# Moving the last pooling group behind a set of scores, and low parts between VectorE and GpSimd, in a decoder step

## The edit

- The low part of unit 8, the first query unit, is made by VectorE behind the clamp of the second head, no longer by GpSimd.
- The product that adds up the flags stands ahead of the third query unit (10), no longer ahead of the second (9).
- VectorE copies the keys of the six short rows right behind the last head's keys, no longer behind the pair sums. GpSimd's next work waits for this copy.
- VectorE makes the low parts of units 10 and 11 ahead of the pair sums and between their second and third level, no longer behind them all.
- TensorE takes the scores of set 6 (the seventh set, counted from 0) ahead of the fourth pooling input, no longer behind it; VectorE multiplies the queries for set 7 ahead of taking that pooling input.

```diff
--- before.py
+++ after.py
@@ -336,8 +336,6 @@
 
 
         def low_on_dve(u):
-            if u == U_Q:
-                return False
             if u < U_G or U_UP <= u < U_UP + 2:
                 return True
             return u % 2 == 0 and u not in (U_G, U_UP + 2)
@@ -379,7 +377,7 @@
 
 
         STAT_STEP = 1
-        FLAG_AT = 1
+        FLAG_AT = 2
         B_F, B_V, B_STAT, B_TOTAL = (0, 1, 2, 3), (4, 5, 6, 7), 7, 4
         B_Q, B_G = (0, 1, 2, 3), (4, 5, 6, 7)
         B_KHIST, B_SHIST, B_FEW = (2, 3), 2, 3
@@ -753,8 +751,8 @@
             level_products(5)
             turned(2)
             increments(1)
+            level_products(6)
             pool_inputs(3)
-            level_products(6)
             turned(3)
             increments(2)
             level_products(7)
@@ -1403,6 +1401,7 @@
 
             clamp(0)
             clamp(1)
+            lo(8)
             log_gate(0)
             clamp(2)
             log_gate(1)
@@ -1418,16 +1417,21 @@
             hist_products(1)
             lo(9)
             key_gate(3)
+            dve.wait_ge(k_ready, HEADS)
+            v.tensor_copy(k_few[:, :, :], keys[:, :, OLD:HIST]).then_inc(few_out, 1)
             dve.wait_ge(f_sum, HEADS)
             hist_products(2)
             hist_products(3)
             own.settle()
             v.tensor_scalar(flag[:, :].unsqueeze(2), gate_decay[:, :, 0:1], 0.0, None, ALU.is_gt).then_inc(flag_ready, 1)
             own.mark(v.tensor_copy(few0, log_f[:, :, OLD:HIST]))
+            lo(10)
             own.settle()
             for l in range(1, LEVELS):
                 if l > 1:
                     dve.wait_ge(tree_ready, l - 1)
+                if l == 3:
+                    lo(11)
                 left, right = pairs(own_sums(l - 1))
                 v.tensor_tensor(own_sums(l).unsqueeze(3), left, right, ALU.add).then_inc(tree_ready, 1)
             dve.wait_ge(tree_ready, LEVELS - 1)
@@ -1437,8 +1441,6 @@
                                      few0.rearrange("p h (n t) -> p h n t", t=2)[:, :, :, 1:2], ALU.add))
             own.settle()
             v.tensor_tensor(few2, few1[:, :, 0:1], few1[:, :, 1:2], ALU.add).then_inc(tree_ready, 1)
-            dve.wait_ge(k_ready, HEADS)
-            v.tensor_copy(k_few[:, :, :], keys[:, :, OLD:HIST]).then_inc(few_out, 1)
 
             def reach_keys(l):
 
@@ -1464,8 +1466,6 @@
                 v.tensor_tensor(u[:, 4:20], near[:, 0:N_OLD], r[:, 0:N_OLD], ALU.mult)
                 v.tensor_tensor(u[:, 20:WIN], near[:, 20:WIN], r[:, 20:WIN], ALU.mult).then_inc(u_taken, 1)
 
-            lo(10)
-            lo(11)
             dve.wait_ge(total_done, 1)
             own.mark(v.tensor_reduce(hsum[0:1, 0, 0:1], ps[0:1, B_TOTAL, 0:HEADS], mybir.AxisListType.X, ALU.max))
             own.settle()
@@ -1598,9 +1598,9 @@
             reach_query(4)
             pick(5)
             states(1)
+            reach_query(5)
             take_u(3)
             lo(22)
-            reach_query(5)
             pick(6)
             states(2)
             reach_query(6)
@@ -1741,8 +1741,6 @@
                 own.mark(instruction)
                 own.settle()
 
-            pool.wait_ge(f_scaled, 1)
-            lo(U_Q)
             pool.wait_ge(few_out, 1)
             few_of = lambda t: t.rearrange("p h (n t) -> p h n t", t=2)
             (k_l, k_r), (k1_l, k1_r) = ((few_of(t)[:, :, :, 0:1], few_of(t)[:, :, :, 1:2]) for t in (k_few[:, :, :], k1_few))
```

## What the kernel has to compute

```python
h = rmsnorm(x, n1)
z = h @ w_in                                   # pooling input u | q | f | i | gate, 512 columns each
y_pool = pool_mix(z[..., :512], ...)           # four groups of 128, windows 2, 4, 8, 16
q = silu(q) * 128 ** -0.5                      # four heads of 128
log_f = logaddexp(log(lb), log1p(-lb) + log_sigmoid(f))
k = (1 - lb) * sigmoid(-f)
# per head, with G the running sum of log_f:
A[t, s] = sum_d q[t, d] * k[s, d] * exp(G[t, d] - G[s, d])      # s <= t
o = A @ v + (q * exp(G)) @ S
x = x + concat(y_pool, norm(o) * silu(gate)) @ w_out
x = x + conv_ffn(rmsnorm(x, n2))               # 2816 wide
```

## The kernel as it stood

| what | value |
|---|---|
| time, median of 3 runs | 356.22 us (355.74 to 358.71) |
| the profiled execution's own time | 356.06 us |
| its span, slowest core | 354.2 us (cores: 350.5 to 354.2) |
| TensorE (PE) busy | 335.0 us, 95% |
| VectorE (DVE) busy | 246.3 us, 70% |
| GpSimd (POOL) busy | 220.4 us, 62% |
| ScalarE (ACT) busy | 189.1 us, 53% |
| mean granted TensorE clock of the cores | 0.988 to 0.993 of full speed |
| chain of waits | PE 80%, DVE 12%, ACT 3%, issue 2%, DMA 1%, POOL 1% |

### One profiled run, no edit

The page is one execution under the profiler, slowest core; times in us unless marked ns, Lnnn a source line. Parts: engine busy times, 40 slices in busy tenths (PEclk is TensorE's granted clock), DMA queues, the critical chain, the costliest instruction groups (busy, mean ns, idle before and its releaser), DMA issues.

```text
span 354.2 us, 6481 instructions; the slowest of 8 cores (350.5 to 354.2 us)
## 1 busy us (share of the span) xinstructions
PE 335.0 (95%) x2566; PEld 324.3 (92%) x2566; DVE 246.3 (70%) x358; ACT 189.1 (53%) x299; POOL 220.4 (62%) x210
## 2 busy tenths in 40 slices
PE   3999997999999999999999999999999999999980
PEld 2997887999999899999899999999999999999970
DVE  3697889884879685878789898887878665132105
ACT  4782796476422445844665655556465556444310
POOL 1002002983999265696899999999899767446302
PEclk9999999999999999999999999999999999999997
DMA  7982932643316045555455555555555555555003
GB/s 201 302 277 71 266 145 71 199 127 114 118 62 65 4 133 198 177 168 187 153 179 179 182 179 176 181 186 175 186 171 190 175 186 178 188 176 191 28 2 126
DMA packets 19231, 55.53 MB, mean 157 GB/s; under 512 B 3958, under 2 KB 5622, under 8 KB 19196
## 3 DMA queue, kind: packets, MB, share of 16 engines
q1 hardware_dynamic: 17312, 54.63, 48.8%
q10 hardware_dynamic: 1884, 0.43, 0.7%
HBM read 53.34 MB, written 1.70 MB: 155 GB/s over the span
## 4 chain that ended last, share of the span: by engine, by line
PE 80%; DVE 12%; ACT 3%; issue 2%; DMA 1%; POOL 1%; SPq 0%; DVEq 0%; ACTq 0%
PE ps L498 80%; DVE w_both L371 1%; DMA w_raw<-in_weights 1%; DVE gate_decay L1376 1%; DVE conv L1665 1%; DVE tree L1393 1%; DVE x L1690 1%; DVE tree L1391 1%; POOL act_f L1849 1%; DVE tree L1229 1%; DVE rstd L1233 1%; DVE tree L1382 1%; DVE tree L1432 1%; DVE gate_decay L1401 1%; ACT conv L1161 1%
## 5 line engine op out<-in xcount | busy, mean ns | idle before, releaser
L498 PE MATMUL ps<-h_hi,w_both 128*128 128x262 f32 (+1 forms) x896 | 165.6, 286 | 1.5 <-DVE w_both L371 1.5
L498 PEld LDWEIGHTS ps<-h_hi,w_both 128*128 128x128 f32 x896 | 138.8, 189 | 2.1 <-issue 1.9
L371 POOL TENSOR_TENSOR w_both<-w_raw,w_both 128x1024 fp32r<-128x1024 f32 x43 | 108.2, 2521 | 49.6 <-DVE keys L1372 31.6
L498 PE MATMUL ps<-h_lo,w_both 128*128 128x262 f32 (+1 forms) x448 | 127.4, 284 | 0.0
L354 ACT CAST w_both<-w_raw 128x1024 fp32r<-128x1024 f32 x86 | 88.7, 1039 | 18.5 <-DMA w_raw<-in_weights 18.3
L498 PEld LDWEIGHTS ps<-h_lo,w_both 128*128 128x128 f32 x448 | 85.1, 190 | 0.0
L371 DVE TENSOR_TENSOR w_both<-w_raw,w_both 128x1024 fp32r<-128x1024 f32 x43 | 62.5, 1456 | 30.8 <-ACT w_both L354 30.8
L498 PE MATMUL ps<-act_hi,w_both 128*128 128x262 f32 x352 | 64.4, 284 | 0.0
L498 PEld LDWEIGHTS ps<-act_hi,w_both 128*128 128x128 f32 x352 | 54.6, 189 | 0.0
L498 PE MATMUL ps<-act_lo,w_both 128*128 128x262 f32 x176 | 50.0, 284 | 0.0
L1665 DVE SCALAR_TENSOR_TENSOR conv<-ext,vec,conv 128x262 f32<-128x262 f32 x22 | 29.3, 1331 | 17.9 <-ACT conv L1161 17.9
(11 more groups left out here) (209 smaller groups left out, 482.1 us busy)
## 6 DMA issues: line engine op xcount, KB each, us to landing
w_raw<-in_weights SPq DMA_DIRECT2D x92, 512.0 KB, 3.4
x<-in_x_win SPq DMA_DIRECT2D x1, 1048.0 KB, 12.0
w_raw<-in_weights SPq DMA_DIRECT2D x4, 256.0 KB, 5.8
x_raw<-in_x_win SPq DMA_DIRECT2D x4, 224.0 KB, 5.6
x_raw<-in_x_win SPq DMA_DIRECT2D x2, 448.0 KB, 9.6
out_y<-x SPq DMA_DIRECT2D x2, 393.0 KB, 3.3
tab<-in_tables SPq DMA_DIRECT2D x1, 288.0 KB, 12.2
out_y<-x SPq DMA_DIRECT2D x1, 262.0 KB, 3.4
```

Source lines behind the costliest of these rows:

```text
L371: v.tensor_tensor(unit_lo(u), unit_raw(u), unit_hi(u).bitcast(F32), ALU.subtract).then_inc(done, 1)
L498: return nc.tensor.matmul(out, lhs, rhs, start=first, stop=last)
```

## Measured

Slower: a run takes 0.83% more time than it did.

The change makes the kernel slower: the ratio of the new times to the old is 1.0083, with a 95% interval of 1.0064 to 1.0102, about 3.0 us. The medians of 20 runs each are 360.01 us and 356.28 us; six of the new ones ran with a pair of cores at a mean clock of 0.91, and the ratio leaves these out.

What follows compares the result with a forecast made beforehand. TensorE, busy 95% of the span with 80% of the chain of waits, was taken as the bound, so only its idle time counts. Terms: -2.1 + 1.1 + 0.2 - 0.2 = -1.0 us, giving 355.0 us, range 353.5 to 356.6.

Steps and rivals of the forecast that it cites:

- The flags and the first query unit: Front part: first query unit's low part leaves GpSimd, VectorE wins about 2.1 us, pays about 1.2; flags about 1.7 us earlier.
- Minus 2.1 us for the front part: TensorE's idle gaps ahead of the flag product (1.46 us) and the third query unit (0.69 us) should both close.
- Plus 1.1 us ahead of set 6: Level stage: TensorE would wait about 1.1 us for a VectorE query step of 2.23 us, slowed beside GpSimd's low part.
- Plus 0.2 us for the late third state: Level stage: VectorE reaches the third state later, behind the moved pooling input and a low part; perhaps 0.2 us.
- Minus at most 0.2 us for the seventh scores: Level stage: the seventh scores lose a small wait of TensorE, under 0.2 us.
- The strongest way to end slower: Level stage eats the advance: score wait and late state cost 2 us, GpSimd delays pooled product 1 us; about 357.2 us.

## Afterwards

### Why the prediction was wrong

It said 355.0 us, 1 us faster; the kernel became 3.0 us slower (ratio 1.0083). The main cause is the move of the seventh set of scores ahead of the fourth pooling input: with this move alone the old kernel became 0.96% slower. The second cause, about as large, is the earlier copy of the short rows' keys: with the scores put back the changed kernel was still 0.34% slower than the old one, and with the copy put back as well it was 0.52% faster. The two don't simply add up: putting the scores back in the changed kernel gave 0.49%, not 0.96%. No run shows the copy put back by itself, with the scores in their new place.

Below, the front part is the stretch of TensorE from the first query unit to the first product with the finished queries, and the level stage the one from there to the last product of squares, in the norm of the heads' output.

- **The flags and the first query unit: right.** The prediction said that VectorE's clamp of the first head would fall from 2.56 to about 0.39 us, that the flags would come some 1.7 us earlier and that TensorE's gap ahead of their product would go. The clamp took 0.39 us, the flags were written 1.7 us earlier, counted from the first query unit on the slowest core of each execution, and the gap went.
- **Minus 2.1 us for the front part: the step that failed first.** The prediction took TensorE's two gaps there, 1.46 us ahead of the flags' product and 0.69 us ahead of the third query unit, as gone, and asked nothing of what follows. The change also moves the copy of the short rows' keys ahead of VectorE's pair sums, and GpSimd waits for that copy. Released early, its key product (2.42 us) and two low parts (2.83 and 2.39 us) run beside the pair sums. Six sums took 7.67 us; with the copy back behind them, 2.12 us. The low part between them and the number that the engines branch on came late, and TensorE lost 0.74 us ahead of the fourth query unit and 1.69 us at the branch. The front part grew by 1.0 us on the average of the cores (19.45 to 20.48 us). With scores and copy both put back, it fell to 18.1 us: the predicted gain was there, and this copy gave it back. Its size was read from one core: in the old kernel the gap ahead of the flags was 1.42 to 1.46 us on three of the eight cores and at most 0.63 us on the others, so the average core had only 1.3 us to gain (19.45 to 18.11 us). On those three it was 2.0 us (20.1 to 18.1 us), and the kernel's time fell by as much (356.95 to 354.99 us). The prediction had read such a hold of VectorE by GpSimd from the rows, on the clamp, and did not look for it at the pair sums.
- **Plus 1.1 us ahead of set 6, the seventh set of scores: right.** TensorE's wait for the queries of this set measured 1.15 us. The VectorE step that makes them takes 2.2 us beside a low part on GpSimd in the old kernel too, but there the fourth pooling input keeps TensorE busy meanwhile; the move takes that cover away. With that low part out of its way the step took 0.69 us and the wait was gone.
- **Plus 0.2 us for the late third state: mis-sized.** TensorE's wait ahead of the fourth head's increments, which need VectorE's state of the third head, measured 0.71 to 0.77 us. Moved alone, the scores cost 1.95 us in the level stage on a core with a steady clock, the sum of the two waits. The changed kernel lost 2.3 us there; the rest came with the early copy of the keys, as with the scores put back the level stage still took 54.9 us, and with the copy put back too 54.5 us, as in the old kernel. With GpSimd's low part of unit 21 and VectorE's of unit 22 both out of the way, both waits were gone.
- **Minus at most 0.2 us for the seventh scores: right.** With both low parts out of the way the level stage took 54.4 instead of 54.5 us.
- **The clock: not foreseen.** On two of eight cores of the profiled execution the granted clock fell to the lower level for 3.4 us after the wait ahead of set 6, and their level stage took 58.1 and 58.4 us, against 56.7 to 56.9 us on the others. The metric is the slowest core, so one such core is enough. Of the 14 runs in the ratio, the five in which some core's mean clock was 0.985 or less took 359.97 to 361.69 us, the other nine 358.02 to 359.26 us; those nine are slower than the old kernel's median of 356.28 us too.

Without a fall of the clock the front part and the level stage lost 3.3 us together on the average core, where the prediction had them win 1.0 us.

The strongest way to end slower that the prediction named, the level stage eating the advance, was the right place. It priced the waits at 2 us, which is what they cost, and then added a pooled product held up by GpSimd, which no trace shows; the front part's loss was not in it. Its terms (2.1 us won, 3 us lost) give 357.0 us from 356.06, not 357.2.

How VectorE is held can be read from the rows. The clamp, with one input from SBUF, and the pair sums and query steps, with two, end 0.1 to 0.6 us after the step of GpSimd that had begun ahead of them. With the scores moved and GpSimd's low part of unit 21 put later, a query step that began 0.07 us ahead of a step of GpSimd kept its 0.69 us. A pick (0.74 us) and state steps (0.34 us), which read PSUM and one operand from SBUF, kept their length in the old kernel beside a low part on GpSimd that ran from 110.38 for 2.81 us. The Trainium skill, page "SBUF — State Buffer", section "Who interferes with whom", states a rule for two inputs: a VectorE instruction that takes both from SBUF contends with a GpSimd instruction that reads SBUF, over a pair of ports that the two engines share, and the order of issue decides who is blocked. The traces agree, with 2.50 us for a sum that began after the low part beside it and ended 0.3 us after it.

What is not settled is why the clock fell on some cores and not on others that waited just as long. In the runs without the two waits (the old kernel, the scores put back, the scores and the copy put back, both low parts out of the way) no core's clock fell between the first query unit and 330 us, though with only the scores put back TensorE still waits 1.6 us at the branch. The Trainium skill, page "TensorE: Matmul & The Clock Gate", section "What's actually happening", names two states of the gate, 1.2 and 2.4 GHz; the clock's records in the profiled executions, which read 0.50 or full speed, agree.

### What to carry to other kernels

Before you move a signal earlier, list what it releases on every engine, and look at which operations will then run side by side: here a copy of 0.18 us, moved up, cost 2.8 us (357.77 against 354.99 us, both with the scores in their old place). A long product between a step and its use hides the length of that step; if you reorder the product, charge the step at its full, held length, and the work that is queued between it and the next use. When a kernel on several cores is timed by its slowest core, a wait of TensorE can cost more than its length: with the scores moved alone, two waits of 1.9 us in all cost 3.4 us on the one core whose clock fell.

### What was not expected of the hardware

A wait of 1.15 us on TensorE, followed by 2.0 us of products of 64 columns, was on some cores followed by a stretch of 3.4 us at the lower clock: on 2 of 8 cores with the whole change and on 1 of 8 with the scores moved alone. A wait of 2.6 us in the same stretch went with such a fall on 6 of 8 cores; on two of them it began during the wait and lasted 10.2 us. A wait of 1.69 us at the branch, ahead of products of 262 columns, was followed by it on none.
